# Turned chunks of a transformer's second block made by matmuls with the weights as stationary operand

## What was changed

Twelve chunks of the second block (eight of `w_in`, four of `w_q`) are made by `turned_piece`: 128 columns of `hi` or `lo` are the stationary operand and the 256 tokens of `hTh` or `hTl` move, so that the chunk stands turned in PSUM at once. A piece then has 48 matmuls of 256 moving columns where it had 24 of 512. The copy to `stage`, the eight transposes and the second copy of each of these chunks are gone; ScalarE copies the turned chunk out of PSUM to its place, and for the LRU gates its gelu reads PSUM directly. The two value chunks stay as they were. In the feed-forward layer the last group's transposes, leading part and rest are made during the group before it, into buffers of their own (`lastTh`, `lastTl`), and GpSimd's queue no longer waits for the store of a modulation row at once: the store is issued after six of the eight loads of a group, and the wait comes after the eighth.

```diff
 IN_CHUNKS = 10
-TURNED = (0, 1, 3, 4, 6, 7, 8, 9)
+TURNED_ROWS = {0: 0, 1: 8, 3: 4, 4: 12}
+V2_CHUNKS = (2, 5)
...
+    lastTh = at("lastTh", [P, 4, SEQ], F32R, A + 32 * K)
+    lastTl = at("lastTl", [P, 4, SEQ], F32R, A + 36 * K)
...
                 pool.wait_ge(sem("modrow"), 2 * a)
                 pool.dma_start(mod_d.rearrange("(a o n) -> a o n", o=1, n=1024)[a - 1],
                                modrow[0:1, :]).then_inc(sem("mod_st"), 16)
-                pool.wait_ge(sem("mod_st"), 16 * a)
...
                 for j in range(8):
                     ada_piece(a, j, False)
-                ada_row_out(a)
+                    if j == 5:
+                        ada_row_out(a)
+                pool.wait_ge(sem("mod_st"), 16 * a)
                 ada_row_in(a)
...
                 if j == 3:
                     silu(0)
 
-            def ffn_hi(b):
+            def ffn_hi(b, to):
                 act.wait_ge(sem("ffn_tr"), b + 1)
-                nc.scalar.copy(factTh[:], quarters(4)).then_inc(sem("ffn_hi"), 1)
-
-            with act.Fori(0, FF_GROUPS - 1) as b:
+                nc.scalar.copy(to[:], quarters(4)).then_inc(sem("ffn_hi"), 1)
+
+            def ffn_group(b):
                 for j in range(12):
                     gate_up_down(b, j)
                     if j == 1:
-                        ffn_hi(b)
+                        ffn_hi(b, factTh)
                     if j == 3:
                         silu(b + 1)
-            ffn_hi(FF_GROUPS - 1)
+                    if isinstance(b, int) and b == FF_GROUPS - 2 and j == 10:
+                        ffn_hi(b + 1, lastTh)
+
+            with act.Fori(0, FF_GROUPS - 3) as b:
+                ffn_group(b)
+            ffn_group(FF_GROUPS - 3)
...
             def lru_gelu(n):
 
-                act.wait_ge(sem("in_tr"), 7 + n)
-                nc.scalar.activation(gyT[:, 4 * n:4 * n + 4, :], quarters(4), ACT.Gelu_apprx_tanh)\
+                act.wait_ge(piece_used, 4 * (Q_IN2 + 8 + n) + 4)
+                if n == 0:
+                    act.wait_ge(sem("values2"), H2)
+                nc.scalar.activation(gyT[:, 4 * n:4 * n + 4, :], quarters(2 * n), ACT.Gelu_apprx_tanh)\
...
-                act.wait_ge(piece_used, 4 * q + 4)
-                if c in TURNED:
-                    n = TURNED.index(c)
-                    if n >= 1:
-                        act.wait_ge(sem("in_tr"), n)
-                    if c == 9:
-                        act.wait_ge(sem("fold_lo"), FOLD_LRU)
-                    if c == 0:
-                        act.wait_ge(sem("fold_lo"), FOLD_ATT)
-                    nc.scalar.copy(stage[:], pair(2 * (c % 2))).then_inc(sem("in_out"), 1)
-                else:
+                if c < 8:
+                    act.wait_ge(piece_used, 4 * q + 4)
+                if c in TURNED_ROWS:
+                    row = TURNED_ROWS[c]
+                    nc.scalar.activation(qkT2[:, row:row + 4, :], quarters(2 * (c % 2)), ACT.Copy,
+                                         scale=SCALE if row < 8 else 1.0).then_inc(sem("in_out"), 1)
+                elif c in V2_CHUNKS:
                     half = 0 if c == 2 else 512
                     nc.scalar.copy(v2[:, :, half:half + 512], pair(2 * (c % 2))).then_inc(sem("in_out"), 1)
+                elif c in (6, 7):
+                    n = c - 6
+                    nc.scalar.copy(lxT[:, 4 * n:4 * n + 4, 3:3 + SEQ], quarters(2 * n)).then_inc(sem("in_out"), 1)
             round_piece(Q_OUT2, 3)
+            lru_gelu(1)
             for n in range(16):
                 q, s = divmod(4 * Q_OUT2 + n, 4)
                 if n < 15:
...
                 act.wait_ge(piece_used, 4 * q + 4)
-                if c >= 1:
-                    act.wait_ge(sem("pq_tr"), c)
-                else:
-                    act.wait_ge(sem("fold_lo"), FOLD_PEER + 4)
-                nc.scalar.copy(stage[:], pair(2 * (c % 2))).then_inc(sem("pq_out"), 1)
+                nc.scalar.copy(pqT[:, 4 * c:4 * c + 4, :], quarters(2 * (c % 2))).then_inc(sem("pq_out"), 1)
...
                 ins.then_inc(sem("ffn_product"), 1)
 
-            def ffn_lo(b):
+            def ffn_lo(b, to, lead):
                 dve.wait_ge(sem("ffn_hi"), b + 1)
-                V.tensor_tensor(factTl[:], quarters(4), factTh[:].bitcast(F32), ALU.subtract).then_inc(sem("ffn_lo"), 1)
+                V.tensor_tensor(to[:], quarters(4), lead[:].bitcast(F32), ALU.subtract).then_inc(sem("ffn_lo"), 1)
...
-                    if (c, s) in ((1, 0), (2, 0), (4, 0), (5, 0)):
-                        n = TURNED.index(c - 1)
-                        row = (0, 8, 4, 12)[n]
-                        dve.wait_ge(sem("in_tr"), n + 1)
-                        V.tensor_scalar(qkT2[:, row:row + 4, :], quarters(4), SCALE if n % 2 == 0 else 1.0, None,
...
+            def turned_piece(q, s, b):
+
+                pe.wait_ge(lo_done, 4 * q + (s + 1))
+                for k in range(4):
+                    for e in range(4):
+                        out, kt = quarters(b)[:, e], 4 * s + k
+                        cut = slice(512 * k + P * e, 512 * k + P * e + P)
+                        T.matmul(out, hi[:, s, cut], hTh[:, kt, :], start=kt == 0 and e % 2 == 0, stop=False)
+                        T.matmul(out, hi[:, s, cut], hTl[:, kt, :], start=False, stop=False)
+                        ins = T.matmul(out, lo[:, s, cut], hTh[:, kt, :], start=False, stop=kt == KT - 1 and e % 2 == 1)
...
                 for s in range(4):
                     pe.wait_ge(sem("fold_lo"), f0 + s + 1)
-                    wide_piece(q, s, b)
+                    turned_piece(q, s, b)
                     if s == 0:
                         norm_turn(f0, 3, src, u)
...
                     pe.wait_ge(sem("ffn_lo"), b + 1)
                 if s >= 1:
                     pe.wait_ge(sem("x_sum"), 4 * b + (s + 1))
-                down_piece(q, s, 6 * (s % 2), factTh, factTl)
+                last = isinstance(b, int) and b == FF_GROUPS - 1
+                down_piece(q, s, 6 * (s % 2), lastTh if last else factTh, lastTl if last else factTl)
...
+                    if j == 2:
+                        pe.wait_ge(sem("ffn_lo"), b + 1)
+                        ada_sum(b + 1, 4, 1 - u)
+                    if isinstance(b, int) and b == FF_GROUPS - 2 and j == 9:
+                        pe.wait_ge(sem("modrow"), 2 * FF_GROUPS)
+                        ffn_turn(b + 1)
...
-            pe.wait_ge(sem("modrow"), 2 * FF_GROUPS)
-            ffn_turn(FF_GROUPS - 1)
...
                 for s in range(4):
                     i = 4 * (c - 3) + s
-                    wide_piece(Q_IN2 + c, s, 2 * (c % 2))
-                    if s == 0 and c - 1 in TURNED:
-                        in_turn(c - 1)
+                    if c in V2_CHUNKS:
+                        wide_piece(Q_IN2 + c, s, 2 * (c % 2))
+                    else:
+                        turned_piece(Q_IN2 + c, s, 2 * (c % 2))
                     if (c, s) == (1, 0):
...
-                if n == 0:
-                    in_turn(9)
...
-            def pq_turn(c):
-                pe.wait_ge(sem("pq_out"), c + 1)
-                if c == 0:
-                    pe.wait_ge(sem("out2"), 4)
-                    pe.wait_ge(sem("fold_t"), FOLD_PEER + 4)
-                else:
-                    pe.wait_ge(sem("pq_T"), c)
-                turn(4, lambda k, m: stage[:, m, P * k:P * k + P]).then_inc(sem("pq_tr"), 1)
...
                 else:
                     for s in range(4):
-                        wide_piece(Q_PQ + c, s, 2 * (c % 2))
+                        turned_piece(Q_PQ + c, s, 2 * (c % 2))
                 if c >= 1:
-                    pq_turn(c - 1)
-                if c >= 2:
-                    key_scores(c - 2)
+                    key_scores(c - 1)
 
...
-            wide_piece(Q_PEER, 0, 0)
-            pq_turn(3)
-            wide_piece(Q_PEER, 1, 0)
-            key_scores(2)
-            wide_piece(Q_PEER, 2, 0)
-            key_scores(3)
-            wide_piece(Q_PEER, 3, 0)
-            pe.wait_ge(sem("pq_out"), 4)
+            for s in range(4):
+                wide_piece(Q_PEER, s, 0)
+                if s == 0:
+                    key_scores(3)
...
```

More of the change, by code:

```diff
@@ L124 @@
     "ffn_hi": "ACT: their leading parts", "ffn_lo": "DVE: and rests", "x_sum": "DVE: chunks added to x, from two",
-    "in_out": "ACT: chunks out of PSUM", "in_tr": "PE: chunks turned", "lx_T": "DVE: turned inputs out of PSUM",
-    "gy_T": "ACT: gelu of the turned gates", "qk_T": "DVE: turned queries and keys out of PSUM",
+    "in_out": "ACT: chunks out of PSUM", "gy_T": "ACT: gelu of the turned gates",
     "wf_in": "DMA: forget weights", "wfh": "ACT: their leading part", "wfl": "DVE: and rest", "f_mm": "PE: forget logits",
@@ L141 @@
     "lru_root": "ACT: their roots", "out2": "DVE: chunks out of PSUM", "out2_sum": "DVE: chunks added to x",
-    "pq_out": "ACT: query chunks out of PSUM", "pq_tr": "PE: turned", "pq_T": "DVE: turned chunks out of PSUM",
```

(119 more changed lines are left out.)

## The program it belongs to

```python
def second_block(x, c, w_ada, b_ada, ...):
    mod = silu(c) @ w_ada + b_ada                  # 12288 numbers: shifts, scales, gates
    sh1, sc1, ga1, sh2, sc2, ga2 = jnp.split(mod, 6, axis=-1)
    h = _rmsnorm(x, g_mix) * (1.0 + sc1[:, None, :]) + sh1[:, None, :]
    proj = h @ w_in                                # queries, keys, values, LRU inputs, LRU gates
    attn = forgetting_attention(q, k, v, log_f)    # 8 heads of 128, causal
    xc = causal_depthwise_conv(lx, conv_w, conv_b)
    lru = rg_lru(xc, ...) * jax.nn.gelu(ly)
    x = x + ga1 * (concat(rmsnorm(attn), rmsnorm(lru)) @ w_out)
    h = _rmsnorm(x, g_ffn) * (1.0 + sc2) + sh2
    q = h @ w_q                                    # experts' queries: 8 heads of two halves of 128
    s1, s2 = q[..., 0, :] @ k1, q[..., 1, :] @ k2  # scores against both key sets, top 16 of each
    ...                                            # experts' down and up products, weighted
```

## Baseline

| what | value |
|---|---|
| time, median of 3 runs | 3516.72 us (3512.55 to 3517.46) |
| the profiled execution's own time | 3511.6 us |
| its span | 3510.0 us |
| PE (matmul) busy | 3429.6 us (98%) |
| PEld (weight load) busy | 2827.2 us (81%) |
| DVE (VectorE) busy | 2240.0 us (64%) |
| ACT (ScalarE) busy | 1395.2 us (40%) |
| POOL (GpSimd) busy | 475.2 us (14%) |
| granted TensorE clock, mean | 0.993 of full speed |
| feed-forward stretch, 780 to 1440 us | PE busy 654.39 of 660.00 us |
| second block's projections, 1525 to 1700 us | PE busy 173.57 of 175.00 us |

### Profiler output for the unedited kernel

One profiled execution on the slowest core, in us unless ns is written; L12 is line 12 of the kernel. 1 busy time (PEld: TensorE's weight loads), 2 busy tenths in 40 slices (PEclk: granted clock), 3 DMA queues, 4 the chain that ended last, 5 costly groups with the idle time before them and its releaser, 6 DMA issues.

```text
span 3510.0 us, 41985 instructions
## 1 busy us (share of the span) xinstructions
PE 3429.6 (98%) x15760; PEld 2827.2 (81%) x15760; DVE 2240.0 (64%) x2053; ACT 1395.2 (40%) x1077; POOL 475.2 (14%) x293
## 2 busy tenths in 40 slices
PE   8999999999999999999998999999999999999997
PEld 7888887877787888778877888888888888888886
DVE  7664545787887887764565494445666655555555
ACT  6343343343333333343554344444333333333332
POOL 0000004200000000100000188663000000000000
PEclk9999999999999999999999999999999999999999
DMA  7555556788887887644454456767666565555552
GB/s 269 192 191 186 187 190 232 297 304 311 310 312 292 313 315 293 237 154 156 157 190 167 169 210 221 234 233 267 224 229 229 199 222 198 202 203 202 197 200 94
DMA packets 148925, 789.04 MB, mean 225 GB/s; under 512 B 14316, under 2 KB 47356, under 8 KB 61656
## 3 DMA queue, kind: packets, MB, share of 16 engines
q1 hardware_dynamic: 85680, 610.47, 47.8%
q0 software_dynamic: 25840, 145.80, 11.4%
q10 hardware_dynamic: 37312, 31.46, 2.8%
HBM read 751.96 MB, written 35.71 MB: 224 GB/s over the span
## 4 chain that ended last, share of the span: by engine, by line
PE 90%; DVE 4%; ACT 2%; issue 2%; DMA 1%; DVEq 0%; SPq 0%; POOLq 0%; ACTq 0%; POOL 0%
PE ps L1709 28%; PE ps L1711 28%; PE ps L1710 28%; PE ps L1737 2%; PE ps L2186 2%; ACT hi L522 1%; DVE adaacc L1227 1%; DMA adaraw<-in_w_ada 1%; PE ps L1895 1%; DVE lo L969 1%; DVE y L1639 0%; PE ps L1855 0%; PE ps L1832 0%; PE ps L2011 0%; DMA mod_scratch<-modrow 0%
## 5 line engine op out<-in xcount | busy, mean ns | idle before, releaser
L522 ACT CAST hi<-raw 128x2048 fp32r<-128x2048 f32 x576 | 1099.9, 1910 | 1880.1 <-PE ps L1711 1871.1
L969 DVE TENSOR_TENSOR lo<-raw,hi 128x2048 fp32r<-128x2048 f32 x500 | 1145.1, 2291 | 885.0 <-ACT hi L522 871.5
L1709 PE MATMUL ps<-hi,hTh 128*128 128x512 f32 x3008 | 1190.9, 396 | 4.5 <-DVE hTl L977 4.5
L1711 PE MATMUL ps<-hi,hTl 128*128 128x512 f32 x3008 | 1174.6, 390 | 0.0
L1710 PE MATMUL ps<-lo,hTh 128*128 128x512 f32 x3008 | 1173.5, 390 | 0.0
L1709 PEld LDWEIGHTS ps<-hi,hTh 128*128 128x128 f32 x3008 | 566.8, 188 | 128.5 <-issue 9.5
L1711 PEld LDWEIGHTS ps<-hi,hTl 128*128 128x128 f32 x3008 | 565.9, 188 | 119.2
L1710 PEld LDWEIGHTS ps<-lo,hTh 128*128 128x128 f32 x3008 | 567.0, 188 | 113.1
L1709 PE MATMUL ps<-hi,pactTh 128*128 128x512 f32 x1024 | 402.7, 393 | 7.5 <-DVE pactTl L1632 4.6
L1711 PE MATMUL ps<-hi,pactTl 128*128 128x512 f32 x1024 | 399.7, 390 | 0.0
L1710 PE MATMUL ps<-lo,pactTh 128*128 128x512 f32 x1024 | 399.5, 390 | 0.0
(11 more groups left out here) (339 smaller groups left out, 2243.2 us busy)
## 6 DMA issues: line engine op xcount, KB each, us to landing
raw<-in_w_peer SPq DMA_DIRECT2D x256, 1024.0 KB, 4.8
raw<-in_w_ffn SPq DMA_DIRECT2D x132, 1024.0 KB, 6.0
adaraw<-in_w_ada POOLq DMA_DIRECT2D x96, 1024.0 KB, 5.7
raw<-in_w_first SPq DMA_DIRECT2D x88, 1024.0 KB, 4.8
raw<-in_w_second SPq DMA_DIRECT2D x72, 1024.0 KB, 4.8
raw<-in_w_merge SPq DMA_DIRECT2D x28, 1024.0 KB, 6.2
w_scratch<-wst ACTq DMA_DIRECT2D x32, 512.0 KB, 3.3
wc<-w_scratch POOLq DMA_DIRECT2D x32, 512.0 KB, 4.9
```

The costliest lines, as they stand in the source:

```text
L522: nc.scalar.copy(hi[:, s, :], raw[:, s, :]).then_inc(hi_done, 1)
L969: V.tensor_tensor(lo[:, s, :], raw[:, s, :], hi[:, s, :].bitcast(F32), ALU.subtract).then_inc(lo_done, 1)
L1709: T.matmul(out, th[stat], hi[:, s, cut], start=start, stop=False)
L1711: return T.matmul(out, tl[stat], hi[:, s, cut], start=False, stop=stop)
```

## Expected

TensorE, busy for 98% of the span, was taken to bound the kernel. Removed work and waits of 21 us, less 12 us added by turned pieces, gave 9 to 10 us less: 3507 us, between 3496 and 3524 us.

## Timing with the edit

The edit hardly moved the run time (-0.18%).

The kernel after takes 3508.46 us (median of 13 runs, 3504.61 to 3511.27), the kernel before, measured beside it, 3514.39 us (13 runs). The ratio is 0.9982 with a 95% interval of 0.9973 to 0.9990, so about 6 us less. The profiled spans are 3510.0 us before and 3506.5 us after. The two profiled executions are 3.5 us apart where the medians are 5.9 us apart, because the one of the kernel before (3511.6 us) lies near the lower end of that kernel's 13 runs. Busy shares hardly moved.

A forecast was written before the change was run, and what follows sets the result against it.

The forecast's parts named there:

- The last group's transposes, leading part and rest are made early: Feed-forward layer's end: the 4.6 us wait ahead of the last group goes, with about 1 us of half-pace matmuls after it.
- The deferred store brings 1 us: Feed-forward layer: of the modulation's 3.0 us wait and smaller ones there, 1 us is credited to the deferred store.
- Ninety-six transposes cost 10.4 us: Twelve chunks of the second block: 8 transposes each are removed; eight took 0.87 us, so 96 take 10.4 us.
- A turned piece takes longer than a wide one: Second block: 48 narrow matmuls take 5.60 to 5.76 us against 5.45 us; 12 us taken as added over 48 pieces.
- The waits of 4.0 us for the staged chunk go: Second block: TensorE's waits for the staged chunk, 4.0 us, are removed along with the transposes.
- The slower side: Turned pieces: weight load doesn't quite hide, 0.135 us a narrow matmul, 49 us added, 3545 us; slower by over 0.2%: 0.18.

## Looking back

### Why the prediction was nearly right in the total and wrong in some of its parts

The forecast was 9 to 10 us less, 3507 us; measured were 3508.46 us, about 6 us less. The main cause of the gain is the end of the feed-forward layer: with its tail alone changed the kernel took 5.4 us less (3507.51 against 3512.93 us), as much as the whole change gives within the uncertainty. The turned chunks, the change's largest part, cost 4.6 us when they were made alone (3517.51 us, ratio 1.0013, 1.0004 to 1.0022). The deferred store brought 3.9 us by medians when alone (3509.0 us), with an interval that just reaches no change. The three add up to 4.7 us less, against the 6 us of the whole.

- *The last group's transposes, leading part and rest are made early, which saves the wait of 4.6 us and about 1 us of matmuls at half pace.* Right. The last stretch between two modulation sums takes 63.7 us before and 57.7 us after, 5.9 us less: the wait of 4.6 us and 1.3 us of slow matmuls.
- *The deferred store brings 1 us.* Too little by about 3 us. The wait of 3.0 us at an early modulation sum was mostly left out. The chain before had the store's 8.25 us in front of the next load there. With the store deferred, the first two groups took 122.7 to 124.1 us in three profiles and without it 126.4 to 130.6 us in three others. With the store alone changed they took 3.7 us less: 2.2 us of waits, and 1.6 us of matmuls that had run at half pace behind them, which the forecast did not count (the sum itself took 2.73 us and then 1.88 us).
- *Ninety-six transposes cost 10.4 us.* Right: eight take 0.87 us, and all of them 10.3 us in the trace before.
- *A turned piece takes longer than a wide one by 0.15 to 0.31 us, 12 us for 48.* At a steady pace the upper end was the exact one: the 256-column matmuls start every 0.120 us, a piece takes 5.76 us against 5.45 us, and 48 would take 14.7 us more. Added up over the whole second block, where wide matmuls also lost more around waits and switches, the turned pieces took 12.8 us more. That the 12 us came so near is partly luck: they were a value taken between two others, and nothing in the forecast stood for these losses. Against 10.3 us of transposes the layout by itself costs TensorE 2.5 us, or 4.3 us at the steady pace.
- *The waits of 4.0 us for the staged chunk go.* They did, but the forecast put nothing in their place, and this is the step that decides that part's sign: TensorE's waits in the second block came to 28.6 us before and 29.0 us after. Before, ScalarE copied the first gate chunk out of PSUM early, and the gelu read its transposes from other banks. After, the gelu is what empties the chunk's banks, and ScalarE does it behind a cast that waits 5.58 us for VectorE. TensorE waited 4.9 us for it and then took 0.43 us a matmul for about eight matmuls, at a granted clock of 0.50, which cost 1.4 us more. With the gelu put ahead of that cast the kernel took 3504.62 us, 2.5 us less than the kernel after by the ratios to the kernel before; the intervals of the two ratios overlap, and the traces differ by 2.4 us at that place. The prediction said nothing of who gives back the banks.
- *The slower side: narrow matmuls at 0.135 us because the load of weights doesn't hide, 3545 us.* It did not happen: the step is 0.120 us.

So the turned part was forecast as 2.4 us less (12 us added, 10.4 and 4.0 us removed) and was about 4 us more, and the store was forecast 3 us too small. The two errors lie in opposite directions, and the second makes up for less than half of the first. The absolute time came nearer than the saving for one more reason: the forecast started from 3516.72 us, the median of 3 runs, and the 13 runs beside the kernel after gave 3514.39 us for the same kernel. The 1.5 us between 3507 and 3508.46 us are luck to that extent. Of the three outcomes the likeliest was said to be faster by over 0.2% (0.57); the measured 0.18% lies within 0.2%, which had 0.25, though the interval (0.10% to 0.27%) reaches into both.

The pace of matmuls, as the trace has it: a step is 227 ns with 512 moving columns and 120 ns with 256. The 256 columns more take 107 ns, 0.418 ns each, which is 2.4 columns in a nanosecond, the upper level of TensorE's clock. The other 256 columns of a step take 107 ns too, so about 13 ns come on top of each matmul at both lengths. Halving the columns doubles how often that is paid: 24 more times 13 ns make 0.31 us a piece, the difference that was measured. With 8 stationary columns the step at 256 columns was 0.117 us, so the size of the load accounts for some 3 ns of it. What the rest consists of no run here shows.

The Trainium skill, in "TensorE: Matmul & The Clock Gate", section "Back-to-back issue gap", gives N/2.4 + 2.5 ns for the isolated gap of a matmul at the upper level of the clock, an estimated 109 ns for 256 columns, and says that in a stream of loads and matmuls both set the spacing. This case's trace has such a stream, with 120 ns a step, and the measurement decides. The same page of the Trainium skill, in section "LDWEIGHTS (loading the stationary operand)", puts a load at its columns over 1.2, by which 128 columns take an estimated 107 ns. The trace agrees in so far as such a load fits behind a step of 120 ns: with 128 stationary columns the step is only 3 ns longer than with 8.

### What to carry to other kernels

Exchanging the operands removes a transpose only at the price of more, shorter matmuls: multiply the extra matmuls by the fixed time of each (13 ns here) before counting the transposes saved, and with three matmuls for each product the extra ones weigh threefold. Here that made 14.7 us at a steady pace (12.8 us in the trace) against 10.3 us of transposes. When a copy out of PSUM is merged with the function behind it, the banks come free only when that function has run, so look at its place in its engine's order: here it was worth a wait of 4.9 us, more than the 4.0 us of waits that the exchange removed. A wait of TensorE that can be moved away is worth more than its length: 4.6 us of waiting at the end of the loop gave 5.9 us in the trace and 5.4 us by the medians, because the matmuls behind the wait had run at half pace.

### What the runs showed of the hardware

- A store of one row of 1024 numbers took 8.25 us from issue to landing in the busy feed-forward stretch, longer than the 5.62 us that the next load of 1 MB took behind it. The twelve such stores of the kernel before took 3.8 to 9.8 us.
- The step of matmuls with 128 stationary columns was 227 ns for 512 moving columns and 120 ns for 256: about 13 ns on top of the columns in both.
- After a wait of 2.4 us the eight records of the squares took 3.66 us instead of 1.73 us, at a granted clock of 0.51: the slower level of TensorE's clock cost nearly as much as the wait ahead of it.
